# A two-layer hybrid backbone on eight cores: who moves the latents' transposes, tile order of heads, and channel transforms in one block

## The chip, the cores and the metric

The kernel runs on all 8 cores of one Trainium2 chip, each with its own share of the batch: four prompt sequences of 256 tokens and one latent sequence of 1024 tokens. The cores do not talk to each other. The metric is the device time of the slowest core, in microseconds.

## The reference

Two groups of tokens go through two layers. Each sub-layer modulates its input (shift, scale, gate from a condition) and ends in `x <- LN(alpha * x + gate * f(x * (1 + scale) + shift))`. Layer 0 is the even one, and the change lies in it:

```python
def even_mixer(h, w_in, q_g, k_g, w_out, ctx_kv):
    proj = h @ w_in
    f, q, k, v = jnp.split(proj, [...], axis=-1)
    q = rms_norm_head(q.reshape(b, s, N_HEADS, HEAD_DIM), q_g)
    k = rms_norm_head(k.reshape(b, s, N_KV_HEADS, HEAD_DIM), k_g)
    if ctx_kv is None:
        attn = block_attention(q, k, v)
    else:
        q = apply_axial_rope(q, ang_r, ang_c)
        k_lat = apply_axial_rope(k, ang_r, ang_c)
        keys = jnp.concatenate([k_lat, ctx_kv[0]], axis=1)
        vals = jnp.concatenate([v, ctx_kv[1]], axis=1)
        attn = block_attention(q, keys, vals)
    return jnp.concatenate([fourier_mix(f), attn], axis=-1) @ w_out, k, v
```

The Fourier mixer is a two-dimensional transform over the tokens and over groups of 64 channels, of which the real part is kept. Behind the mixer follows a feed-forward with a 3-tap convolution (d_ff 2816). Layer 1 has a gated convolution in place of attention and the same feed-forward.

## The kernel before, in words

Every engine has a program of its own, written out by hand in program order; an event that one engine raises and another waits for is a semaphore value. There is no scheduler: what stands behind a waiting instruction on an engine waits too. h = 0 is the prompt's half of the tokens (1024), h = 1 the latents'.

**Opening.** Slices of the modulation's weights (ada) are multiplied with the condition as they arrive, the prompt's tokens are modulated, and the f part of the projection of the prompt (`f_tile(0, ...)`) is made.

**`qkv_pass`, 16 tiles of 128 tokens**, g = 0 to 7 of the prompt, 8 to 15 of the latents. For tile g TensorE makes the q, k and v products (`qkv_tile`, 16 matmuls), a step of the Fourier transform over tokens (`dft_prompt` or `dft_sample`), for g > 7 also a channel transform of the prompt (`dft_channels(0, ...)`, three matmuls), the transposes of tile g-2 (`transposes`, six), and in tiles 4 to 7 two f tiles of the latents (`F1_AT`), all in bank 7. ScalarE (`qkv_tile`, `root`) copies q and k out (`q32`), squares them, takes the root of tile g-1 (Ln and Exp), copies v and the transform's results. VectorE sums the squares (`mean_square`), moves the transposes of tile g-2 out of PSUM (`move_transposed`), makes the heads of tile g-1 (`heads`: q and k times their root, in bf16, what the transposes read), and for latents applies the gains (`gains`) and the cosine half of the rotation (`rotate`). GpSimd does the q half of the prompt's heads, and for latents the sine products (two) and the sum (`rotate`, event `rt`). The latents' heads read that sum.

**`attention_prompt`, 16 units**: scores of unit u+2, values of u, turning back of u-1; ScalarE's exponential; VectorE's `normalise` and `put_back`. Between the units TensorE does what `FILL_AT` says in bank 6: the transposes of the latents' tiles 6 and 7, eight channel transforms of the latents, the last two modulation slices.

**`attention_sample`, 96 units** (8 jobs of 12 key tiles), between them the prompt's output projection (`output_part`), its gate and residual on VectorE (`output_half`, squares, sums), the slices of layer 1's modulation, and from unit 57 on the prompt's first norm: `total_sums`, `stats_half` (TensorE), `variance_half` (VectorE), `root_first` (ScalarE), eight `normalise_first` (VectorE), one in three units. `OUT_END` is 56. At the end of each job VectorE normalises (`normalise(1, ...)`), TensorE turns back, VectorE puts back (`put_back`), and the values of the next job wait for that, as they use the same bank.

**The rest**: feed-forward, projections, the convolution mixer, for both halves, one after the other.

What sets the order within a VectorE tile is this loop:

```python
            for g in range(16):
                h, i = divmod(g, 8)
                mean_square(h, i)
                if h == 1:
                    gains(i)
                if g > 1:
                    move_transposed((g - 2) // 8, (g - 2) % 8)
                if g > 0:
                    heads(g - 1)
                if h == 1:
                    rotate(i)
```

## Time and profile before

| what | us |
|---|---|
| median of 3 runs | 1526.58 (1526.19 to 1533.77) |
| the profiled execution, its own time | 1525.2 |
| its span on the slowest core | 1523.6 (all cores 1518.8 to 1523.6) |
| opening, until the products of tile 0 | 67 |
| prompt tiles, until the products of tile 8 | 118.77 |
| latents' tiles, until the transposes of tile 13 in tile 15 | 165.3 |
| the prompt's attention with its fills, until the latents' first scores | 203.8 |
| the latents' attention, until the first feed-forward | 335.1 |
| the rest | 1523.6 |

All stretches are of core 0. A row of the timeline gives start and duration of one or several instructions of a kind that lie together, and in brackets how long the engine had been idle and which engine ended that. PE is TensorE, DVE VectorE, ACT ScalarE, POOL GpSimd. TensorE's line L404 is every matmul, L454 the transposes of a tile; ScalarE's L862 and VectorE's L1120, L1126 and L1129 are helpers, so the shapes tell the operations apart.

### The profile page before, as it was taken

The numbers are of one execution on the slowest core, as the hardware profiler recorded it, in microseconds if no ns is written. First come the engines' busy times: TensorE is split into PE (matmuls) and PEld (weight loads), VectorE is DVE, ScalarE is ACT, GpSimd is POOL, SyncE is SP. The second block draws the span as 40 slices with busy tenths as digits, with TensorE's granted clock in tenths as the row PEclk, the third lists the DMA queues.
The fourth block names the chain that finished last, engine by engine and source line by source line (L and its number), as shares of the span: only waits on it lengthen the run. The fifth ranks groups of instructions, "written<-read, shape, count | busy, mean of one in ns | idle before, by whom it ended". The sixth has DMA issues, their size and how long they took to land.

```text
span 1523.6 us, 22245 instructions; the slowest of 8 cores (1518.8 to 1523.6 us)
## 1 busy us (share of the span) xinstructions
PE 1425.9 (94%) x8322; PEld 683.5 (45%) x8322; DVE 1057.3 (69%) x1127; ACT 655.4 (43%) x730; POOL 487.2 (32%) x385
## 2 busy tenths in 40 slices
PE   1789789889999999999999999999999999999996
PEld 0345444444444444444444444444444444444465
DVE  0267744588777697999524977977998525999557
ACT  0344578774444333555312423424555313444324
POOL 1135403203444432444331004005344332354322
PEclk9999889889999999999999999999999999999998
DMA  9967637976444533444544335334444533579202
GB/s 192 241 141 114 100 57 127 145 147 125 83 71 83 100 66 56 82 71 77 103 78 73 71 63 98 62 57 77 75 79 79 96 66 65 109 136 187 45 29 83
DMA packets 39769, 145.03 MB, mean 95 GB/s; under 512 B 5360, under 2 KB 9968, under 8 KB 39408
## 3 DMA queue, kind: packets, MB, share of 16 engines
q0 software_dynamic: 29584, 122.57, 47.2%
q1 hardware_dynamic: 10080, 21.05, 4.6%
q8 instruction: 68, 1.11, 0.3%
q14 instruction: 37, 0.30, 0.1%
HBM read 252.52 MB, written 9.44 MB: 172 GB/s over the span
## 4 chain that ended last, share of the span: by engine, by line
PE 85%; DVE 6%; DMA 4%; ACT 3%; issue 2%; POOL 0%; DVEq 0%; ACTq 0%; POOLq 0%
PE psall L404 84%; DMA slot<-w_ada 3%; DVE convr L1120 2%; DVE x L1120 1%; ACT convr L862 1%; DMA slot<-w_qkv 1%; ACT x L862 1%; DVE convr L1243 0%; DVE h L1126 0%; DVE x L1123 0%; DVE h L1129 0%; PE psall L711 0%; ACT rstd L862 0%; DVE x L1129 0%; ACT actr L862 0%
## 5 line engine op out<-in xcount | busy, mean ns | idle before, releaser
L404 PE MATMUL psall<-h,slot 128*128 128x512 bf16 x3840 | 843.5, 380 | 0.4 <-issue 0.4
L404 PEld LDWEIGHTS psall<-h,slot 128*128 128x128 bf16 x3840 | 372.0, 98 | 441.7 <-issue 3.8
L1123 DVE SCALAR_TENSOR_TENSOR convr<-psall,vec,convr 128x1023 f32<-128x1023 f32 (+1 forms) x352 | 447.2, 1280 | 70.0 <-ACT convr L862 51.1
L862 ACT ACTIVATE convr<-psall,vec 128x1024 f32<-128x1024 f32 x176 | 196.0, 1114 | 295.4 <-POOL actr L1675 152.3
L404 PE MATMUL psall<-actr,slot 128*128 128x512 bf16 (+1 forms) x1378 | 294.5, 376 | 2.4 <-DVE x L1123 2.4
L1123 DVE SCALAR_TENSOR_TENSOR x<-psall,dv,x 128x1024 f32<-128x1024 f32 (+2 forms) x88 | 86.9, 991 | 207.9 <-PE psall L404 207.8
L1675 POOL TENSOR_TENSOR actr<-convr 128x1024 bf16<-128x1024 f32 x88 | 208.4, 2368 | 26.5 <-ACT convr L862 23.0
L404 PEld LDWEIGHTS psall<-actr,slot 128*128 128x128 bf16 x1378 | 134.7, 98 | 160.8 <-issue 3.4
L862 ACT ACTIVATE convr<-x 128x1024 f32<-128x1024 f32 (+2 forms) x72 | 62.2, 866 | 265.2 <-DVE x L1123 256.7
L1657 POOL DMA_DIRECT2D slot<-w_up x88 | 51.3, 583 | 384.2 <-PE psall L404 373.9
L1120 DVE TENSOR_TENSOR x<-x,rstd 128x1024 f32<-128x1024 f32 (+2 forms) x160 | 168.0, 1068 | 3.0 <-ACT rstd L862 0.5
L1733 POOL TENSOR_TENSOR convr<-convr 128x1024 f32<-128x1024 f32 (+2 forms) x60 | 125.1, 2085 | 115.3 <-ACT convr L862 101.9
L862 ACT ACTIVATE x<-psall,negb 128x1024 bf16<-128x1024 f32 x112 | 120.7, 1116 | 21.7 <-PE psall L404 21.3
L862 ACT ACTIVATE convr<-convr 128x1024 f32<-128x1024 f32 (+1 forms) x120 | 99.3, 827 | 16.9 <-DVE convr L1123 15.2
L404 PE MATMUL psall<-slot,h 128*128 128x512 bf16 (+1 forms) x384 | 80.3, 366 | 15.3 <-DMA slot<-w_f 7.2
L404 PE MATMUL psall<-x 128*128 128x65 bf16 (+1 forms) x960 | 77.1, 248 | 9.4 <-ACT x L862 8.9
L862 ACT ACTIVATE convr<-psall 128x640 f32<-128x640 f32 (+2 forms) x56 | 39.2, 731 | 93.0 <-PE psall L404 77.4
L1120 DVE TENSOR_TENSOR convr<-convr,x 128x1024 f32<-128x1024 f32 (+5 forms) x60 | 62.9, 1048 | 6.6 <-DVE x L1123 2.0
L404 PEld LDWEIGHTS psall<-x 128*128 128x128 bf16 (+1 forms) x960 | 40.6, 101 | 59.6 <-issue 58.0
L862 ACT ACTIVATE h<-x,dv 128x1024 bf16<-128x1024 f32 x40 | 49.3, 1232 | 38.7 <-DVE x L1120 38.7
L404 PEld LDWEIGHTS psall<-slot,h 128*128 128x128 bf16 x384 | 37.7, 101 | 50.9 <-issue 25.6
L404 PE MATMUL psall<-actr,x 128*128 128x256 bf16 (+2 forms) x458 | 56.1, 281 | 0.1
(84 smaller groups left out, 749.2 us busy)
## 6 DMA issues: line engine op xcount, KB each, us to landing
slot<-w_up POOLq DMA_DIRECT2D x88, 512.0 KB, 5.6
slot<-w_ada POOLq DMA_DIRECT2D x32, 768.0 KB, 10.6
slot<-w_down POOLq DMA_DIRECT2D x25, 704.0 KB, 7.2
slot<-w_conv POOLq DMA_DIRECT2D x16, 768.0 KB, 7.5
x<-xT SPq DMA_DIRECT2D x16, 512.0 KB, 13.8
slot<-w_out POOLq DMA_DIRECT2D x16, 512.0 KB, 5.6
yT<-x SPq DMA_DIRECT2D x8, 512.0 KB, 5.7
x<-w_down POOLq DMA_DIRECT2D x5, 704.0 KB, 14.4
```

Of the source, the lines that this page charges most:

```text
L404: return pe.e.matmul(*a, **k)
L862: return act.e.activation(out=out, in_=in_, func=func, scale=scale, bias=bias)
L1120: return dve.e.tensor_tensor(out=out, in0=in0, in1=in1, op=op)
L1123: return dve.e.scalar_tensor_tensor(out=out, in0=in0, scalar=scalar, in1=in1, op0=op0, op1=op1)
L1657: pool.e.dma_start(out=slots[SLOT_OF[name]][:, 0:n], in_=src).then_inc(*C.inc("slot%d_in" % SLOT_OF[name], "w", *name))
L1675: return pool.e.tensor_tensor(out=out, in0=in0, in1=in1, op=ALU.mult)
L1733: pool.e.tensor_tensor(out=sacc[:, 0:n], in0=zsq[0][:, 0:n] if d == 1 else sacc[:, 0:n], in1=zsq[d % 2][:, 0:n], op=ALU.add).then_inc(*C.i ...
```

## The change

Transposes, heads and root of tile g-1 all stand in tile g. On TensorE the transposes of g-1 follow the transform step of g. On ScalarE the root of g-1 leads, ahead of the two copies of tile g. On VectorE the heads of g-1 lead, and the moves of the latents' transposes, but for the last tile's, are ScalarE's. The f tiles of the latents shift: one in tile 4, two in 5 and 6, three in 7. The eight channel transforms of the latents stand in one block behind tile 15, in banks 0 to 3, the last two slices and the last transposes behind the first two scores, and the prompt's attention has no fills and four banks instead of three. In the latents' attention `normalise` leads what VectorE does in the last unit of a job, and the second half of the first norm's statistics comes one unit later, its root and what follows three units later.

```diff
-F1_AT = {4: (0, 1), 5: (2, 3), 6: (4, 5), 7: (6, 7)}
+F1_AT = {4: ((), (0,)), 5: ((1,), (2,)), 6: ((3,), (4,)), 7: ((5,), (6, 7))}
...
-FILL_AT = {0: ("tr", 6), 2: ("ch", 0, 0), 3: ("ch", 0, 1), 5: ("ch", 1, 0), 6: ("ch", 1, 1), 8: ("ch", 2, 0),
-           9: ("ch", 2, 1), 11: ("ch", 3, 0), 12: ("ch", 3, 1), 14: ("tr", 7), 15: ("mod",)}
...
 # TensorE, qkv_pass
-                for n in F1_AT.get(g, ())[0:1]:
+                for n in F1_AT.get(g, ((), ()))[0]:
                     f_tile(1, n, 7)
...
-                if g > 1:
-                    transposes((g - 2) // 8, (g - 2) % 8)
-                for n in F1_AT.get(g, ())[1:]:
+                if g > 0:
+                    transposes((g - 1) // 8, (g - 1) % 8)
+                for n in F1_AT.get(g, ((), ()))[1]:
                     f_tile(1, n, 7)
...
 # TensorE, attention_prompt
+        def tiles_end():
+            for c in range(4):
+                dft_channels(1, c, 0, 2 * (c % 2))
+                dft_channels(1, c, 1, 2 * (c % 2) + 1)
+
+        def last_slices():
+            claim([6], ("modlast",))
+            for s in (14, 15):
+                ada_mms(0, s, bank(6)[:, 6 * s - 84:6 * s - 78], s == 14)
+
         def attention_prompt():
+            tiles_end()
             scores(0, 0, 0)
             scores(0, 1, 1)
+            last_slices()
+            transposes(1, 7)
             for u in range(16):
-                claim([prompt_bank(u)], ("attn", 0, u))
+                claim([4 + u % 4], ("attn", 0, u))
...
-                if u in FILL_AT:
-                    fill(*FILL_AT[u])
...
 # TensorE, attention_sample
-                if u in (OUT_END + 5, OUT_END + 8):
+                if u in (OUT_END + 5, OUT_END + 9):
                     stats_half(0 if u == OUT_END + 5 else 1)
...
 # ScalarE, qkv_tile and qkv_pass
             act.wait_ge("qkv", h, i)
+            if g > 0:
+                root((g - 1) // 8, (g - 1) % 8)
...
             activate(sq32, qk, AF.Square).then_inc(*C.inc("act_done", "sq", h, i))
-            if g > 0:
-                root((g - 1) // 8, (g - 1) % 8)
...
+        def move_transposed(i):
+            ptr = bank(4 + i % 2).bitcast(BF16)[:, 0:768].rearrange("p (m n) -> p m n", n=128)
+            act.wait_ge("tr", 1, i)
+            activate(qT[1][:, :, i * 128:(i + 1) * 128], ptr[:, 0:4, :], AF.Copy)
+            activate(kT[1][:, :, i * 128:(i + 1) * 128], ptr[:, 4:6, :], AF.Copy).then_inc(
+                *C.inc("act_done", "kT", 1, i))
...
                     fold_prompt(i // 2, i % 2)
+                    if i > 0:
+                        move_transposed(i - 1)
...
 # ScalarE, attention_prompt: the copies of the block, then
+            exponential(0, 0)
+            act.wait_ge("ada", 0, 15)
+            activate(mod[:, 0, 84:96], bank(6)[:, 0:12], AF.Copy).then_inc(*C.inc("act_done", "modlast"))
+            for u in range(1, 16):
+                exponential(0, u)
...
-                if u == OUT_END + 10:
+                if u == OUT_END + 13:
                     root_first()
...
 # VectorE, qkv_pass
+                if g > 0:
+                    heads(g - 1)
                 mean_square(h, i)
                 if h == 1:
                     gains(i)
-                if g > 1:
-                    move_transposed((g - 2) // 8, (g - 2) % 8)
-                if g > 0:
-                    heads(g - 1)
-                if h == 1:
                     rotate(i)
+                if 0 < g < 9:
+                    move_transposed(0, g - 1)
...
+            for c in range(2):
+                dve.wait_ge("bd", 1, c, 1)
+                b = bank(2 * c + 1)
+                cp(hh[1][:, c, 512:513], b[:, 0:1])
+                cp(hh[1][:, c, 513:1024], b[:, 511:0:-1]).then_inc(*C.inc("dve_done", "fo", 1, c, 1))
             heads(15)
+            move_transposed(1, 7)
...
 # VectorE, attention_sample
+                if u % 12 == 11:
+                    normalise(1, u // 12)
                 for d in range(8):
                     if u == OUT_DONE[d, 0] + 1:
                         output_half(d, 0)
...
-                if u in (OUT_END + 6, OUT_END + 9):
+                if u in (OUT_END + 6, OUT_END + 10):
                     variance_half(0 if u == OUT_END + 6 else 1)
-                at = u - OUT_END - 11
+                at = u - OUT_END - 14
...
-                if u % 12 == 11:
-                    normalise(1, u // 12)
```

Two places of the order of instructions. First VectorE in a latents' tile. Before, the reduction of the squares, the mean, the gain, the moves of the transposes (two copies), the heads (512 and 256 wide), the cosine product:

```order
L1243 TENSOR_REDUCE convr<-convr 128x10 [waits act_done]
L1126 TENSOR_SCALAR convr<-convr 128x10 [waits dve_done]
L1120 TENSOR_TENSOR convr<-convr 128x640
L1129 COPY x<-psall 128x4x128 [waits pe_done]
L1129 COPY x<-psall 128x2x128
L1120 TENSOR_TENSOR convr<-convr 128x512 [waits pool_done,act_done]
L1120 TENSOR_TENSOR convr<-convr 128x256
L1120 TENSOR_TENSOR convr<-convr 128x640 [waits dve_done]
```

Of the change, from the heads of one tile to those of the next:

```order
L1129 TENSOR_TENSOR convr<-convr 128x512 [waits pool_done,act_done,pe_done]
L1129 TENSOR_TENSOR convr<-convr 128x256
L1252 TENSOR_REDUCE convr<-convr 128x10 [waits act_done]
L1135 TENSOR_SCALAR convr<-convr 128x10 [waits dve_done]
L1129 TENSOR_TENSOR convr<-convr 128x640
L1129 TENSOR_TENSOR convr<-convr 128x640 [waits dve_done]
L1129 TENSOR_TENSOR convr<-convr 128x512 [waits pool_done,act_done,pe_done]
```

The copies are gone, and the heads, which wait for GpSimd's sum (`pool_done`), stand ahead of the next reduction and gain instead of behind them.

Then TensorE at the end of tile 15. Before, the transposes of tile 13, then at once the scores, the values of the first unit and the transposes of tile 14 as a fill:

```order
L454 MATMUL psall<-cbfs,convr 128x128 [waits dve_done]
L454 MATMUL psall<-cbfs,convr 128x128 x5
L404 MATMUL psall<-actr 128x256 x4
L404 MATMUL psall<-actr 128x256 [waits act_done]
L404 MATMUL psall<-actr 128x256 x3
L404 MATMUL psall<-actr 128x256 [waits act_done]
L404 MATMUL psall<-actr 128x256 x3
L404 MATMUL psall<-actr,x 128x65 x8
L454 MATMUL psall<-cbfs,convr 128x128 [waits dve_done]
L454 MATMUL psall<-cbfs,convr 128x128 x5
```

Of the change, from the last channel transform on, with the last slices (scT) and the transposes of tile 15 ahead of the units:

```order
L396 MATMUL psall<-actr,cbfs 128x511 [waits dve_done]
L396 MATMUL psall<-actr,cbfs 128x511
L396 MATMUL psall<-actr,cbfs 128x1
L396 MATMUL psall<-actr 128x256 [waits act_done]
L396 MATMUL psall<-actr 128x256 x3
L396 MATMUL psall<-actr 128x256 [waits act_done]
L396 MATMUL psall<-actr 128x256 x3
L396 MATMUL psall<-scT,slot 128x2 [waits slot1_in]
L396 MATMUL psall<-scT,slot 128x2 x23
L396 MATMUL psall<-scT,slot 128x2 [waits slot3_in]
L396 MATMUL psall<-scT,slot 128x2 x23
L446 MATMUL psall<-cbfs,convr 128x128 [waits dve_done]
```

What was spread over the sixteen units stands ahead of them, and every unit's values now wait behind the transposes of tile 15.

## Rows read from the trace of the kernel before

**Rows 1.** The page of the kernel before: the chain that ended last, by line.
```profile
PE psall L404 84%; DMA slot<-w_ada 3%; DVE convr L1120 2%; DVE x L1120 1%; ACT convr L862 1%; DMA slot<-w_qkv 1%; ACT x L862 1%; DVE convr L1243 0%; DVE h L1126 0%; DVE x L1123 0%; DVE h L1129 0%; PE psall L711 0%; ACT rstd L862 0%; DVE x L1129 0%; ACT actr L862 0%
```

**Rows 2.** Busy time by stretches: stretch, its us, busy us of each engine, TensorE's granted clock, DMA share, GB/s.
```profile
121.70:165.30 43.60, 42.27 (x386) 24.72 (x384) 36.91 (x57) 19.93 (x58) 27.73 (x26) 1.00 0.85 135
165.30:203.80 38.50, 25.25 (x316) 14.29 (x318) 23.73 (x70) 21.96 (x32) 6.66 (x8) 0.76 0.34 54
203.80:281.00 77.20, 73.77 (x887) 33.75 (x887) 33.60 (x58) 64.38 (x60) 23.62 (x18) 0.96 0.69 112
281.00:335.10 54.10, 41.13 (x624) 24.88 (x622) 39.87 (x50) 41.67 (x40) 5.73 (x10) 0.81 0.84 136
335.10:1523.60 1188.50, 1171.45 (x5586) 547.02 (x5582) 883.55 (x809) 471.58 (x464) 397.40 (x285) 0.99 0.46 83
```

**Rows 3.** Timeline, prompt tiles: start, duration, engine, line, operation, tiles, [idle before <- what ended it].
```profile
73.30 1.28 ACT L862 ACT_TABLE_LOAD   x1
...
90.37 2.29 PE L404 MATMUL psall<-slot,h 128*128 128x512 bf16 x5 [3.17 <-DVE h L1126]
...
96.03 4.49 PE L404 MATMUL psall<-slot,h 128*128 128x512 bf16 x24
...
101.73 6.21 PE L404 MATMUL psall<-slot,h 128*128 128x512 bf16 x32 [0.44 <-ACT actr L862]
...
106.42 1.30 ACT L862 ACTIVATE convr<-psall 128x640 f32<-128x640 f32 x2 [2.11 <-PE psall L404]
...
107.61 0.52 ACT L862 ACTIVATE convr<-convr 128x10 f32<-128x10 f32 x2
...
109.08 6.21 PE L404 MATMUL psall<-slot,h 128*128 128x512 bf16 x32 [0.37 <-ACT actr L862]
...
109.39 0.81 DVE L1120 TENSOR_TENSOR convr<-convr 128x640 f32<-128x640 f32 x1
...
110.77 1.17 DVE L1129 CAST convr<-actr 128x256 bf16<-128x256 f32 x1
```

**Rows 4.** Timeline, latents' tiles: tile 8's products, then the tiles 12 and 13.
```profile
118.77 2.76 PE L404 MATMUL psall<-slot,h 128*128 128x512 bf16 x16
...
147.29 1.30 ACT L862 ACTIVATE convr<-psall 128x640 f32<-128x640 f32 x2 [3.04 <-PE psall L404]
...
148.21 1.54 POOL L1701 TENSOR_TENSOR convr<-convr 128x640 f32<-128x640 f32 x1 [1.35 <-DVE convr L1120]
...
148.69 0.82 DVE L1243 TENSOR_REDUCE convr<-convr 128x10 f32<-128x640 f32 x1 [0.62 <-ACT convr L862]
...
149.70 0.82 DVE L1120 TENSOR_TENSOR convr<-convr 128x640 f32<-128x640 f32 x1
...
150.73 2.13 POOL L1675 TENSOR_TENSOR convr<-convr 128x320 f32<-128x320 f32 x2 [0.44 <-DVE convr L1120]
...
150.97 2.18 DVE L1120 TENSOR_TENSOR convr<-convr 128x512 bf16<-128x512 f32 x2
...
153.30 1.30 ACT L862 ACTIVATE convr<-psall 128x640 f32<-128x640 f32 x2 [3.10 <-PE psall L404]
```

**Rows 5.** Timeline, after the last tile: heads of tiles 14 and 15, and GpSimd.
```profile
168.99 2.65 DVE L1120 TENSOR_TENSOR convr<-convr 128x512 bf16<-128x512 f32 x1
...
169.37 1.72 POOL L1675 TENSOR_TENSOR convr<-convr 128x320 f32<-128x320 f32 x2
...
174.75 1.03 DVE L1120 TENSOR_TENSOR convr<-convr 128x512 bf16<-128x512 f32 x2 [1.85 <-ACT x L862]
```

**Rows 6.** Timeline, the prompt's attention: three exponentials back to back.
```profile
190.34 3.12 ACT L862 ACTIVATE x<-psall,negb 128x1024 bf16<-128x1024 f32 x3
```

**Rows 7.** Timeline, the latents' attention: waits in units 6, 24 and before the root.
```profile
215.12 0.74 PE L404 MATMUL psall<-scT,slot 128*128 128x2 bf16 x24 [0.49 <-DMA slot<-w_ada]
...
239.68 0.38 PE L711 MATMUL psall<-cbfs,convr 128*128 128x128 bf16 x4 [1.59 <-DVE convr L1120]
...
298.41 1.15 ACT L862 ACTIVATE rstd<-rstd,epsln 128x1024 f32<-128x1024 f32 x1 [3.32 <-DVE rstd L1123]
```

More of the change, by code:

```diff
@@ L331, in down_at @@
         return x0[:, DFF * (d - 2):DFF * (d - 1)]
-    def tr_bank(h, i):
-        return 6 if h == 1 and i >= 6 else 4 + i % 2
-    def prompt_bank(jb):
-        return (4, 5, 7)[jb % 3]
     def up_pair(c, part):
@@ L708, in turn_back @@
             nt = jobs_of(h)[jb][2] // 128
-            ot = bank(prompt_bank(jb) if h == 0 else value_bank(jb)).bitcast(BF16)
+            ot = bank(4 + jb % 4 if h == 0 else value_bank(jb)).bitcast(BF16)
             for t in range(nt):
@@ L929, in qkv_pass @@
                 if h == 0:
-                    for n in F1_AT.get(g, ())[0:1]:
+                    for n in F1_AT.get(g, ((), ()))[0]:
                         f_copy(1, n, 7)
@@ L1345, in put_back @@
             j, q0, nq, _ = jobs_of(h)[jb]
[L1346 removed]
+            b = 4 + jb % 4 if h == 0 else value_bank(jb)
             dve.wait_ge("ot", h, jb)
```

53 lines of the change are left out of this document (17 added, 36 removed).

## The prediction

> **What bounds the kernel now.** I read the page's chain of waits first [rows 1]: it runs through TensorE's matmuls for 84% of the span. So the kernel is long where TensorE works without a break, and a change can only gain or lose where TensorE waits. The table of busy time by stretches [rows 2] says where that is. From 335.1 us to the end TensorE is busy 1171.45 of 1188.5 us, and the change touches nothing there: whatever moves the moment 335.1 moves the end by the same. The latents' tiles (121.7 to 165.3) are nearly full, 42.27 of 43.6 us. The prompt's attention (165.3 to 203.8) is the hole: 25.25 us busy of 38.5, at a granted clock of 0.76. The latents' attention has a second hole at its end (281 to 335.1: 41.13 of 54.1). So the working below is three sums for three stages, plus small terms.
>
> In the timeline of a prompt tile [rows 3] the reader should see a chain from one engine to the next: ScalarE copies the tile's products (from 106.42), the root follows at 107.61, VectorE scales q at 109.39, GpSimd multiplies after that, and the cast of k ends at 111.94. TensorE does not feel it, as it transposes the tile before; it waits 0.37 us. A stretch of 32 matmuls (an f tile, the products of a tile, an f tile) takes it 6.21 us: by their columns 1.73, 2.60 and 1.73. In tile 4 it does wait, 3.17 us, for the modulated latents, and its next five matmuls take 2.29 us.
>
> In a latents' tile [rows 4] the pitch is 6.01 us (147.29 to 153.30 for the same two copies). VectorE bounds it: its heads (the two operations from 150.97, 2.18 us) end at 153.15, the copies of the next tile wait for that, and its reduction waits for the copies. GpSimd's rotation and sum run beside this and nobody waits for them.
>
> **Prompt tiles.** Now tile g transposes tile g-1, and TensorE's products of tile g+1 stand behind that. The chain, from the end of the products: 0.37 to ScalarE, which now does the root first (0.52), 0.10 to VectorE, then 2.55 from the start of VectorE's multiply to the end of the cast (109.39 to 111.94), 0.14 back: 3.68 us. Tiles 1 to 4 have 0.45 us of transform in the meantime and else nothing. The pitch is 3.68 + 0.33 (transposes) + 2.60 (products) = 6.6 us. The first root needs a table load (1.28 from 73.30 [rows 3]) and ended at 75.1; now it stands ahead of two copies that together take 1.30 us and ends at 73.8. The transposes of tile 0 are done 0.1 + 2.55 + 0.14 + 0.33 later, so the products of tile 2 start near 76.9; those of tile 5 three pitches and 2.35 us (one f tile, one slice of the modulation) later, 99.05. Before: 96.03. That is +3.0, though one f tile fewer is done. Tiles 5 and 6: 3.68 + 0.33 + 1.73 + 2.60 = 8.34 against 7.35 (109.08 less 101.73, the second f tiles of tiles 5 and 6), +2.0 together. Tile 7: +1.0 the same way, 1.73 for the f tile put there, and 1.1 because f tiles 6 and 7 now follow each other in one bank with a ScalarE copy (0.6 and its handovers) between them: +3.8. **Sum +8.8.** For TensorE's clock I add 2.0: after the wait of 3.17 us five matmuls took 2.29 us, where 1.73 for eight makes 1.08 for five, and tiles 2 to 4 now have a wait of about 3.1 us each. Bounds 0 and 6.
>
> **Latents' tiles.** Heads lead, so VectorE's queue is: heads of g-1, reduction, gain, rotation of g, and then it stands until the sum of g, on GpSimd, is done, since the next heads read it. That puts GpSimd into the loop: gain of g, rotation and sum on GpSimd, heads of g, reduction and gain of g+1. Heads: 1.03 where GpSimd stands still [rows 5], not the 2.18 beside it. Reduction to gain 1.01, gain 0.82 [rows 4]. Then VectorE's cosine product (0.81 and 0.17 of handover) and GpSimd's two sine products. In these rows the two take 2.13 us where VectorE works too, 1.72 where they had the way free [rows 5], while the first of VectorE's heads alone took 2.65, where both take 1.03 undisturbed. So such operations go one after the other, and I take 0.98 + 1.72 = 2.70. Sum on GpSimd 1.54, handover 0.15. Total **7.25 us a tile** against 6.01; bounds 6.7 (2.13 side by side) and 7.5. The Trainium skill, "SBUF — State Buffer", section "SBUF: two separate sides", says why: a VectorE operation with two SBUF inputs and a GpSimd operation hold the shared ports for a whole instruction, the loser blocks. By it the pitch is 7.25; without it 6.7 and the total 3.3 less. The trace agrees: 2.65 against less than 1.03.
>
> From the start of the products of tile 8 to the first heads of the loop is 12.3 us (2.60, then 3.54 until the prompt's last cast, 1.8 to the end of the gain, 2.70, 1.54 and handovers), six pitches are 43.5, and the transposes of tile 14 come 1.2 later: 57.0. Before, the transposes of tile 13, in the same place of tile 15, ended 46.5 us after the start of tile 8 (118.77 [rows 4] to 165.3): **+10.5**. ScalarE's moves of the transposes (two operations, some 0.9 us) cost nothing: it is busy 19.93 of 43.6 us. If that cover were gone they'd cost 7 us in all. VectorE loses the same copies (0.61) and gains no time by it, as it stands in a wait.
>
> **Prompt's attention.** Before: 38.5 us [rows 2]. After, from the transposes of tile 14: eight channel transforms (0.45 each) with ScalarE's and VectorE's copies, the last of them on ScalarE about 6.2 us later; the second pair of scores; the last two slices (1.35), and at 8 us the transposes of tile 15, whose heads had to wait a full pitch. The second exponential ends at 9.5. Then 14 exponentials at 1.04, what three back to back show [rows 6], 14.6 us. TensorE kept up with them. Last values, normalising and turning back 1.9. Total 26.1: **-12.4**. Bounds 24.5 (all of it closer together) and 29 (the clock at half for ten units, as it was for 18 of the 38.5 us by the mean of 0.76).
>
> **Latents' attention.** The last slices free their slots earlier, so the next ones' transfers start earlier; I take 0.5 for a short wait for them in the seventh unit [rows 7]: -0.5. The clock was at half at the start, behind the wait for the last slices (the mean of 0.96 over the 77.2 us up to 281 makes it 6 us; ScalarE's exponentials hide some): -1.2. Normalising leads now in units 23 and 59. The wait for it (1.59 us [rows 7]) goes, but the put-back, which the next values wait for, now stands behind some 3.4 and 2.4 us of VectorE work, which was ahead of the normalising: values of unit 24 start 0.5 later, of unit 60 0.3 later. What is late next is thus the put-back. The square root of the first norm moves three units back. ScalarE no longer stands 3.32 us before it. But the eight normalisations on VectorE start from the root, and from there on VectorE has one job after another almost to the end of the stage (39.87 us busy of 54.1, most of the rest ahead of the root). The second half of the statistics comes one unit later and the root about 1.9 us later than now, so this chain eats the gain: 0 (bounds -3.3 and +1.5). **Sum -0.9.**
>
> **Together:** 8.8 + 2.0 + 10.5 - 12.4 - 0.9 = +8.0 on the profiled execution's 1525.2 us, 1533.2; the median shown stands 1.4 above it, so **1534.6 us**, 0.52% slower. A measurement of this kernel can tell some 0.5%, 7.6 us, from no change, so the likeliest number lies on the line itself. Its own range is 1529 to 1540.
>
> **Rivals.**
> *TensorE's clock falls in every prompt tile and in some of the latents'.* For it: the wait of 3.17 us with matmuls at twice their time behind it. Against: the latents' tiles, with their short waits, are at 1.00 throughout. It decides if the products of tiles 2 to 4 take 5.2 instead of 2.6: +6 instead of +2, and a little more in the latents' tiles, **1541**. The Trainium skill, "TensorE: Matmul & The Clock Gate", section "HAM oscillation", tells of a kernel in which each tile waited and then started at the slow clock, every time. The wait of 3.17 us is the one place where this trace agrees. Chance 0.17.
> *GpSimd's products and VectorE's overlap after all* and handovers are shorter: pitch 6.7, tiles 5 to 7 cost half: **1526** to 1528, no change. For it: 2.13 beside VectorE's work. Chance 0.15.
> *The chain does not reach TensorE.* In place of my 3.68 us and 7.25 us the heads are ready when TensorE has done its own work of a tile (some 5.8 us in the latents' tiles: 6.01 times 42.27 over 43.6). It would need the loop through GpSimd to be 1.5 us shorter than its parts, or the sum of tile g-1 to be ready without the gain of g-1 having waited. Then 9 us of the latents' tiles and about 9 of the prompt's are not lost, and the attention's gain stands: **1516**. Against: each part of the loop is a row. For: the heads drop from 2.18 to 1.03, and the waits of VectorE for copies go. Chance 0.18.
> The change does what it says: the order of instructions shows heads first.
>
> **How the numbers follow.** Forecast 0.50, rivals 0.17, 0.15, 0.18. Of the forecast's half about 0.28 lies above 1534.2 and 0.22 between. Slower by over 0.5%: 0.28 + 0.17 = 0.45. Within: 0.22 + 0.15 = 0.37. Faster: 0.18. The range 1520 to 1544 takes in the forecast, the clock and the overlap, and leaves out most of the last rival and a few hundredths above.
>
> **What would show it.** Right: TensorE's transposes wait for VectorE or GpSimd in every tile, prompt tiles 5 and 6 at 8.3 us, latents' tiles at 7.2 with VectorE waiting for GpSimd's sum; the prompt's attention, from tile 14's transposes to the latents' first scores, 26 us; ScalarE free of the 3.3 us wait, and the feed-forward's start unmoved by it. Wrong: a latents' pitch under 6.2, heads that still take 2 us, or a start of the feed-forward below 335.

## The result and the profile after

The changed kernel takes 1536.5 us (median; 1535.07 to 1538.3), the kernel before on the same chip 1527.0. The ratio is 1.0061, 95% interval 1.0048 to 1.0075: slower by 0.6%, 9.5 us. Executions in which the cores of one die ran at a visibly lower clock are left out of all ratios of this document. The profiled execution of the changed kernel took 1535.07 us; its spans by core are 1529.1 to 1533.5, and its rows are of the slowest core, core 5, while those of before are of core 0. TensorE's matmuls are on L396 now, the transposes on L446, ScalarE's helper on L858, VectorE's on L1129 to L1138, GpSimd's sine products on L1681 and its sum on L1707.

Busy time by stretches (columns as in [rows 2]): the prompt's tiles from within the products of tile 0, the latents' tiles from the products of tile 8, the prompt's attention from the transposes of tile 14, the latents' attention, the rest:

```profile
66.86:131.42 64.56, 45.76 (x309) 25.93 (x308) 32.43 (x58) 27.11 (x66) 13.55 (x13) 0.92 0.52 129
131.42:189.08 57.66, 46.90 (x408) 27.00 (x405) 27.65 (x48) 28.31 (x80) 33.72 (x33) 0.97 0.64 112
189.08:215.21 26.13, 22.95 (x308) 13.21 (x310) 17.59 (x59) 21.29 (x29) 5.12 (x6) 0.87 0.68 113
215.21:346.33 131.12, 116.16 (x1510) 59.82 (x1509) 73.12 (x108) 106.27 (x98) 28.31 (x26) 0.88 0.69 112
346.33:1533.50 1187.17, 1170.61 (x5584) 546.31 (x5582) 883.88 (x809) 471.96 (x464) 397.87 (x285) 0.99 0.45 83
```

The hole of [rows 2] is closed: the prompt's attention takes 26.13 us with TensorE busy 22.95. But TensorE now idles 18.8 us in the prompt's tiles, before 8.6 (51.77 less 43.17 busy, from 67 to 118.77), and 10.8 in the latents', which were nearly full.

TensorE in the prompt's tiles, as a timeline; each row of six matmuls is the transposes of the tile before:

```profile
75.99 0.80 PE L446 MATMUL psall<-cbfs,convr 128*128 128x128 bf16 x6 [4.25 <-DVE convr L1138]
76.58 5.16 PE L396 MATMUL psall<-slot,h 128*128 128x512 bf16 x16
...
85.15 0.80 PE L446 MATMUL psall<-cbfs,convr 128*128 128x128 bf16 x6 [2.97 <-DVE convr L1138]
85.75 4.02 PE L396 MATMUL psall<-slot,h 128*128 128x512 bf16 x16
...
93.24 0.49 PE L446 MATMUL psall<-cbfs,convr 128*128 128x128 bf16 x6 [3.04 <-DVE convr L1138]
93.58 2.76 PE L396 MATMUL psall<-slot,h 128*128 128x512 bf16 x16
...
99.82 0.49 PE L446 MATMUL psall<-cbfs,convr 128*128 128x128 bf16 x6 [3.04 <-DVE convr L1138]
...
109.21 0.50 PE L446 MATMUL psall<-cbfs,convr 128*128 128x128 bf16 x6 [1.81 <-DVE convr L1138]
...
117.73 0.49 PE L446 MATMUL psall<-cbfs,convr 128*128 128x128 bf16 x6 [1.54 <-DVE convr L1138]
...
126.03 0.49 PE L446 MATMUL psall<-cbfs,convr 128*128 128x128 bf16 x6 [1.32 <-DVE convr L1138]
...
129.10 1.89 PE L396 MATMUL psall<-slot,h 128*128 128x512 bf16 x8 [0.84 <-ACT actr L858]
```

Every tile waits for VectorE's cast. The pitch of tiles 3 to 4 is 6.58 us (93.24 to 99.82), of tiles 5 to 7 8.52 and 8.30. The sixteen matmuls of tile 2's products take 5.16 us behind the wait of 4.25, those of tile 3 4.02; those of tile 4 take 2.76. The granted clock over these three is 0.53, 0.69 and 1.00.

VectorE in a latents' tile, with the start of the next, as a timeline:

```profile
166.23 1.03 DVE L1129 TENSOR_TENSOR convr<-convr 128x512 bf16<-128x512 f32 x2 [3.53 <-PE psall L396]
167.17 0.81 DVE L1252 TENSOR_REDUCE convr<-convr 128x10 f32<-128x640 f32 x1
168.09 0.17 DVE L1135 TENSOR_SCALAR convr<-convr 128x10 f32<-128x10 f32 x1
168.17 1.75 DVE L1129 TENSOR_TENSOR convr<-convr 128x640 f32<-128x640 f32 x2
...
173.45 1.03 DVE L1129 TENSOR_TENSOR convr<-convr 128x512 bf16<-128x512 f32 x2 [3.53 <-PE psall L396]
```

GpSimd in the same tile:

```profile
169.21 2.26 POOL L1681 TENSOR_TENSOR convr<-convr 128x320 f32<-128x320 f32 x2 [2.68 <-DVE convr L1129]
171.67 1.54 POOL L1707 TENSOR_TENSOR convr<-convr 128x640 f32<-128x640 f32 x1 [0.20 <-POOL convr L1681]
```

The pitch is 7.22 us, against 6.01 in [rows 4]. VectorE stands for 3.53 of it. The row names TensorE as the releaser, but TensorE had been done: the heads wait for three engines, and what ended 0.24 us before 173.45 is GpSimd's sum (171.67 + 1.54). So the loop is there: heads and reduction 1.94, gain 0.82 to 168.99, 2.68 to the start of the sum, 1.54, 0.24.

In the latents' attention TensorE's wait of 1.59 us for the normalisation in unit 24 [rows 7] is gone, and a wait for the put-back stands in its place:

```profile
252.49 0.64 PE L396 MATMUL psall<-x 128*128 128x65 bf16 x16 [2.16 <-DVE h L1138]
```

The end of this stage. VectorE's last operation of the first norm, then the normalising of the last job:

```profile
344.01 0.81 DVE L1135 TENSOR_SCALAR h<-x,dv 128x1024 bf16<-128x1024 f32 x1
344.74 0.16 DVE L1138 COPY mod<-psall 128x6 f32<-128x6 f32 x1
344.81 0.20 DVE L1349 RECIPROCAL convr<-psall 128x8 f32<-128x8 f32 x1
```

TensorE at the same place, and before:

```profile
343.04 0.40 PE L396 MATMUL psall<-x 128*128 128x65 bf16 x8 [0.61 <-ACT x L858]
345.95 0.58 PE L704 MATMUL psall<-cbfs,convr 128*128 128x128 bf16 x4 [2.51 <-DVE convr L1129]
...
334.88 0.38 PE L711 MATMUL psall<-cbfs,convr 128*128 128x128 bf16 x4 [1.32 <-DVE convr L1120]
```

ScalarE has its root (at 310.67, 1.14 us) directly behind an exponential: the wait of 3.32 [rows 7] is gone. But VectorE runs one job after another to 344.82, and TensorE waits 2.51 us at the end instead of 1.32. The stage took 131.12 us, before 131.3.

### The profile page after: what moved, and what is told of

It reads as the page before. It is cut to its first block, busy times and chain, and to the rows that moved or that the text cites. A ratio compares the mean times of both kernels' runs of the same rounds, so it can differ in the third digit from the quotient of the medians.

```text
span 1533.5 us, 22239 instructions; the slowest of 8 cores (1529.1 to 1533.5 us)
## 1 busy us (share of the span) xinstructions
PE 1426.7 (93%) x8322; PEld 684.1 (45%) x8322; DVE 1042.8 (68%) x1109; ACT 663.2 (43%) x748; POOL 489.4 (32%) x385
## 4 chain that ended last, share of the span: by engine, by line
PE 84%; DVE 6%; DMA 4%; issue 2%; ACT 2%; POOL 2%; DVEq 0%; ACTq 0%; POOLq 0%
PE psall L396 83%; DMA slot<-w_ada 3%; DVE x L1129 2%; DVE convr L1129 2%; DMA slot<-w_qkv 1%; POOL convr L1681 1%; ACT x L858 1%; POOL convr L1707 1%; DVE x L1132 0%; DVE convr L1138 0%; ACT convr L858 0%; DVE actr L1129 0%; PE psall L446 0%; PE psall L704 0%; DVE convr L1252 0%
## 5 line engine op out<-in xcount | busy, mean ns | idle before, releaser
L396 PE MATMUL psall<-h,slot 128*128 128x512 bf16 x3840 | 844.2, 380 | 0.0
L396 PEld LDWEIGHTS psall<-h,slot 128*128 128x128 bf16 x3840 | 372.4, 98 | 441.3 <-issue 4.0
L858 ACT ACTIVATE convr<-psall,vec 128x1024 f32<-128x1024 f32 x176 | 196.4, 1116 | 297.1 <-POOL actr L1681 152.2
L396 PE MATMUL psall<-actr,slot 128*128 128x512 bf16 (+1 forms) x1378 | 294.5, 376 | 2.4 <-DVE x L1132 2.4
L1681 POOL TENSOR_TENSOR actr<-convr 128x1024 bf16<-128x1024 f32 x88 | 208.4, 2369 | 26.5 <-ACT convr L858 23.0
L396 PEld LDWEIGHTS psall<-actr,slot 128*128 128x128 bf16 x1378 | 134.6, 98 | 160.8 <-issue 3.4
L858 ACT ACTIVATE convr<-x 128x1024 f32<-128x1024 f32 (+2 forms) x72 | 62.3, 867 | 263.1 <-DVE x L1132 252.3
L1129 DVE TENSOR_TENSOR x<-x,rstd 128x1024 f32<-128x1024 f32 (+2 forms) x160 | 168.1, 1068 | 2.7 <-ACT rstd L858 0.5
L858 ACT ACTIVATE x<-psall,negb 128x1024 bf16<-128x1024 f32 x112 | 121.2, 1119 | 24.0 <-PE psall L396 23.7
L858 ACT ACTIVATE convr<-convr 128x1024 f32<-128x1024 f32 (+1 forms) x120 | 99.4, 828 | 59.1 <-PE psall L396 38.4
L396 PE MATMUL psall<-slot,h 128*128 128x512 bf16 (+1 forms) x384 | 82.4, 373 | 12.3 <-DMA slot<-w_f 6.8
L396 PE MATMUL psall<-x 128*128 128x65 bf16 (+1 forms) x960 | 78.6, 251 | 11.6 <-ACT x L858 7.4
L1129 DVE TENSOR_TENSOR convr<-convr 128x640 f32<-128x640 f32 (+3 forms) x50 | 38.1, 775 | 57.7 <-ACT convr L858 33.6
L396 PEld LDWEIGHTS psall<-x 128*128 128x128 bf16 (+1 forms) x960 | 41.4, 102 | 62.5 <-issue 60.9
L1129 DVE TENSOR_TENSOR convr<-convr,x 128x1024 f32<-128x1024 f32 (+5 forms) x60 | 63.2, 1054 | 6.3 <-DVE x L1132 1.6
L858 ACT ACTIVATE h<-x,dv 128x1024 bf16<-128x1024 f32 x40 | 49.4, 1235 | 39.3 <-DVE x L1129 39.3
L858 ACT ACTIVATE convr<-psall 128x640 f32<-128x640 f32 (+2 forms) x56 | 38.3, 730 | 53.3 <-PE psall L396 52.4
L396 PEld LDWEIGHTS psall<-slot,h 128*128 128x128 bf16 x384 | 38.8, 104 | 49.1 <-issue 24.4
```

The source lines that it names most:

```text
L396: return pe.e.matmul(*a, **k)
L858: return act.e.activation(out=out, in_=in_, func=func, scale=scale, bias=bias)
L1129: return dve.e.tensor_tensor(out=out, in0=in0, in1=in1, op=op)
L1681: return pool.e.tensor_tensor(out=out, in0=in0, in1=in1, op=ALU.mult)
```

## The experiments

The same mark differs by up to 4 us between the cores of one execution, so all kernels are compared by stage. A stage is read from the timelines of all eight cores of the profiled execution, and the table gives the median of the eight, in us. The marks are ScalarE's copy of the products of tile 0, TensorE's transform in tile 8, ScalarE's copy of tile 15, the latents' first scores, the first feed-forward, the end. The third mark lies ahead of the transposes from which the prediction counted, about 3 us ahead of them in the change and at the same moment before. So the table books some 3 us less to the latents' tiles, and as much less to the gain behind them, than the prediction's terms do.

| kernel | ratio to before (95%) | prompt's tiles | latents' tiles | prompt's attention | latents' attention | rest |
|---|---|---|---|---|---|---|
| before | | 52.0 | 43.9 | 37.9 | 132.2 | 1186.7 |
| after | 1.0061 (1.0048 to 1.0075) | 65.7 | 52.1 | 29.0 | 132.1 | 1186.5 |
| e1_block_alone | 0.9951 (0.9934 to 0.9969) | 52.9 | 43.9 | 33.3 | 131.6 | 1188.2 |
| e2_norm_alone | 0.9997 (0.9980 to 1.0014) | 52.5 | 43.9 | 38.4 | 132.0 | 1188.9 |
| e3_latents_old_order | 1.0022 (1.0003 to 1.0041) | 65.5 | 41.1 | 31.0 | 132.7 | 1187.4 |
| e4_prompt_old_order | 0.9969 (0.9949 to 0.9989) | 52.7 | 51.8 | 29.2 | 131.7 | 1186.5 |
| e5_filler | 1.0035 (1.0022 to 1.0048) | 61.5 | 51.6 | 27.8 | 132.6 | 1186.5 |
| e6_sum_on_vectore | 1.0071 (1.0057 to 1.0084) | 65.5 | 48.4 | 31.1 | 131.2 | 1187.4 |
| e7_transposes_g2 | 0.9976 (0.9965 to 0.9987) | 52.3 | 48.5 | 32.5 | 132.3 | 1186.7 |
| e8_block_spread_banks | 0.9903 (0.9888 to 0.9918) | 52.8 | 40.7 | 26.7 | 130.5 | 1188.7 |
| e9_moves_alone | 0.9979 (0.9969 to 0.9990) | 51.8 | 40.7 | 37.3 | 132.7 | 1186.7 |
| e10_sum_spread_banks | 1.0048 (1.0030 to 1.0066) | 65.4 | 48.3 | 27.5 | 132.8 | 1187.0 |
| e11_spread_and_norm | 0.9899 (0.9884 to 0.9914) | 52.1 | 40.7 | 26.6 | 131.1 | 1188.2 |

By the stages the change costs 13.7 in the prompt's tiles and 8.2 in the latents', and gives 8.9 back in the prompt's attention. The rest, in which all kernels are the same program, scatters over 2.4 us from one profiled execution to another, so differences of a stage below 1 us are not read. The opening ahead of the first mark, again the same program, is not in the table: its median lies between 67.0 and 67.8 us in before, after and e1 to e4, and between 68.1 and 69.3 in e5 to e11. The table's differences of the change add up to 12.7 us where the times differ by 9.5, so a sum of stages is good to some 3 us only.

The latents' tiles and the prompt's attention must be read together. Their sum is 81.8 before and 81.1 after, so over both nothing is lost or won, and what is left of the change is the price in the prompt's tiles. That is no sign that the two stages' edits do nothing: with the latents' tiles in the old order (e3) the sum is 72.1. The block and ScalarE's moves give 9.7 us, and the order of the latents' tiles takes 9.0 of it.

### e1_block_alone

```diff
-FILL_AT = {0: ("tr", 6), 2: ("ch", 0, 0), 3: ("ch", 0, 1), 5: ("ch", 1, 0), 6: ("ch", 1, 1), 8: ("ch", 2, 0),
-            return (4, 5, 7)[jb % 3]
+            return 4 + jb % 4
         def attention_prompt():
+            tiles_end()
             scores(0, 0, 0)
             scores(0, 1, 1)
+            last_slices()
+            transposes(1, 6)
+            transposes(1, 7)
```

> The kernel before with only the block: eight channel transforms behind tile 15 in banks 0 to 3, first two scores, the last slices, the transposes of tiles 14 and 15, then sixteen units without fills in four banks. Tiles and first norm stay as before. Theory of the prediction (sum of -12.4 us for the prompt's attention): from the transposes of tile 13 (165.3) to the latents' first scores 27 to 28 us instead of 38.5, a little more than the 26.1 of the change, as the heads of tile 15 stand behind the rotation of tile 15 (they ended at 175.8 before) and TensorE waits for them ahead of the units; time 1515 to 1517. Rival (the stage is short in the change only because its last heads are early: with the tiles of before the units start late and the copies of the block push them further): 31 us or more, time 1520 or above.

1520.0 us. The stage is 33.3, not 27 to 28: the rival holds, and the block by itself is worth 4.6 us of this stage in the old order of tiles (by the ratio, 7.5 us of the whole, 4.7 to 10.1). TensorE in the block, as a timeline:

```profile
166.42 1.06 PE L402 MATMUL psall<-actr,cbfs 128*128 128x511 bf16 x6
...
170.09 0.59 PE L402 MATMUL psall<-actr,cbfs 128*128 128x511 bf16 x3 [0.87 <-ACT h L862]
174.50 2.78 PE L402 MATMUL psall<-actr,cbfs 128*128 128x511 bf16 x9 [3.81 <-DVE h L1132]
```

VectorE beside it:

```profile
169.77 3.92 DVE L1123 TENSOR_TENSOR convr<-convr 128x512 bf16<-128x512 f32 x3
173.60 1.41 DVE L1132 CAST h<-psall 128x1 bf16<-128x1 f32 x4
```

VectorE is to copy the first two mirrored transforms out of banks 1 and 3, but the heads of tile 14 and the cosine product of tile 15 stand ahead of these copies for 3.92 us, and TensorE waits 3.81 for a bank. Its next nine matmuls take 2.78 us at a granted clock of 0.50; the six at 166.42 took 1.06 at 1.00. In the change the heads of tile 14 are already done when the block begins, and the same wait is short:

```profile
192.41 1.51 PE L396 MATMUL psall<-actr,cbfs 128*128 128x511 bf16 x9 [0.24 <-DVE h L1138]
```

### e2_norm_alone

```diff
-                if u in (OUT_END + 5, OUT_END + 8):
+                if u in (OUT_END + 5, OUT_END + 9):
-                if u == OUT_END + 10:
+                if u == OUT_END + 13:
                     root_first()
-                at = u - OUT_END - 11
+                at = u - OUT_END - 14
...
+                if u % 12 == 11:
+                    normalise(1, u // 12)
                 for d in range(8):
```

> The kernel before with only the order of the first norm and of normalise in the latents' attention. Theory: the chain of eight normalisations on VectorE starts with the root and fills the rest of the stage, so the wait of ScalarE (3.3 us) goes and nothing is won: the first feed-forward starts at 335.1 to 336.5 and the time is 1527 to 1528.5. Rival (the wait of ScalarE was worth something): feed-forward at 332 to 334, time 1524 to 1526.

1526.53 us, 0.9997 of before; the stage is 132.0 against 132.2. Nothing, as expected for the time. Core 0's feed-forward began at 337.9, later than the 336.5 I allowed, but the median core shows no such loss.

### e3_latents_old_order and e4_prompt_old_order

For tiles above 8 (e3) or below 8 (e4) the order of before is put back into the changed kernel, on TensorE, ScalarE and VectorE; e4 also does the f tiles two by two again. Of e3 the part on VectorE:

```diff
-                if g > 0:
+                if 0 < g < 9:
                     heads(g - 1)
                 mean_square(h, i)
                 if h == 1:
                     gains(i)
+                if g > 8:
+                    heads(g - 1)
+                if h == 1:
                     rotate(i)
```

and of e4 the part on TensorE:

```diff
-                if g > 0:
+                if 1 < g < 9:
+                    transposes(0, g - 2)
+                if g > 7:
                     transposes((g - 1) // 8, (g - 1) % 8)
```

> The changed kernel with the latents' tiles in the order of before (heads behind reduction and gain, root behind the copies, transposes of tile g-2 in tile g); ScalarE still moves the transposes. Theory: GpSimd's sum is out of the loop, the pitch goes from 7.23 to about 5.8 to 6.0 us, seven or eight tiles give 10 to 11 us back and the late heads of tile 15 take some 1.5 us of it: 1526 to 1528. Rival (the pitch of 7.2 comes from TensorE's clock or from ScalarE's moves): pitch 6.6 or more, time 1532 or above.

> The changed kernel with the prompt's tiles in the order of before (f tiles two by two, transposes of tile g-2, root and heads trailing), latents' tiles as in the change. Theory: the prompt tiles' chain of root, multiply, cast and transposes comes off TensorE's path, its clock stays up in tiles 2 and 3, and the products of tile 8 start at 118.8 to 119.5 instead of 131.4, so the time is 1524 to 1526. Rival (the lost time is in the shift of the f tiles into tile 7 and the slower start of the latents' tiles, which stay): products of tile 8 at 123 or later, time 1528 or above.

e3 took 1530.5 us. The latents' tiles fall from 52.1 to 41.1, the 10 to 11 us expected, but the stage behind them rises by 2.0 and the time falls by 6 only, some 3 less than I had expected; most of that lies in the stages behind the tiles, whose sum is 3.5 higher. VectorE of core 0, as a timeline:

```profile
161.47 0.82 DVE L1257 TENSOR_REDUCE convr<-convr 128x10 f32<-128x640 f32 x1 [0.88 <-ACT convr L861]
...
167.19 0.82 DVE L1257 TENSOR_REDUCE convr<-convr 128x10 f32<-128x640 f32 x1 [0.88 <-ACT convr L861]
```

The pitch is 5.72 us. The latents' tiles' loss is gone, and the prompt's attention still keeps 6.9 of its 8.9 us of gain; the other 2.0 were the leading heads'. e4 took 1522.4 us: the prompt's tiles are at 52.7, and the time falls by 14, more than the 10.5 to 12.5 expected.

### e5_filler: how much of it is TensorE's clock

```diff
+                for k in range({1: 12, 2: 8, 3: 8, 4: 8}.get(g, 0)):
+                    mm(bank(7), hh[0][:, k % 8, 0:128], wslot("f", 0)[:, 0:512], start=k == 0, stop=False,
+                       skip_group_check=True)
                 if g > 0:
                     transposes((g - 1) // 8, (g - 1) % 8)
```

> The changed kernel with matmuls that compute nothing used (bank 7, 512 wide, 12 in tile 1 and 8 each in tiles 2, 3, 4) put between the transform and the transposes of these tiles, where TensorE waits 4.25, 2.97, 3.04 and 3.04 us. Theory (part of the prompt tiles' loss is TensorE's clock: products of tile 2 took 5.16 us and of tile 3 4.02 instead of 2.76): the products take 2.76 in every tile, and as they are a link of the chain those of tile 5 start about 3.7 us earlier and the products of tile 8 too: 1532.5 to 1534, against 1536.5 of the changed kernel. Rival (the slow products are not on the path, or the clock is low for another reason than the wait): products as slow as before or the same start of tile 8, time 1536 or above.

1533.0 us, in the range expected. TensorE's timeline, tiles 2 and 3, with the eight fillers at 82.43:

```profile
79.39 2.76 PE L396 MATMUL psall<-slot,h 128*128 128x512 bf16 x16
81.99 0.60 PE L396 MATMUL psall<-actr 128*128 128x256 bf16 x4
82.43 1.89 PE L396 MATMUL psall<-slot,h 128*128 128x512 bf16 x8
85.56 0.49 PE L446 MATMUL psall<-cbfs,convr 128*128 128x128 bf16 x6 [1.24 <-DVE convr L1141]
85.89 2.76 PE L396 MATMUL psall<-slot,h 128*128 128x512 bf16 x16
```

More work and less time: the products of tiles 2 to 4 take 2.76 us each at a granted clock of 1.00 (from 72 to 99 us it is 1.00, in the change 0.81), the pitch is 6.50 (79.06, the transposes ahead of these rows, to 85.56), and the prompt's tiles are 4.2 us shorter. That is what the clock costs there; the other 9.5 of the 13.7 stay with the clock up, and are the chain.

### e6_sum_on_vectore and e10_sum_spread_banks: the loop through GpSimd

```diff
                     gains(i)
                     rotate(i)
+                    rotated(i)
...
-            pool.e.tensor_tensor(out=rt1, in0=rt1, in1=rt2, op=ALU.add).then_inc(...)
```

> The changed kernel with the rotation's sum on VectorE, behind its cosine product, instead of on GpSimd (1.54 us there, about 0.8 for an operation of this shape on VectorE). Theory (the latents' pitch is the loop gain, GpSimd's sine products, sum, heads, reduction): pitch 7.23 less 1.54 and its handovers plus 0.82, about 6.4 to 6.5 us, and 5 us less in all: 1531 to 1532. Rival (the pitch is set by the transposes of tile g-1 behind ScalarE and TensorE, or by the number of operations on VectorE, which gets one more): 7.2 us or more, no gain.

VectorE in e6:

```profile
166.93 0.82 DVE L1129 TENSOR_TENSOR convr<-convr 128x640 f32<-128x640 f32 x1 [1.72 <-POOL convr L1687]
167.99 1.03 DVE L1129 TENSOR_TENSOR convr<-convr 128x512 bf16<-128x512 f32 x2 [0.24 <-DVE convr L1129]
...
173.41 0.82 DVE L1129 TENSOR_TENSOR convr<-convr 128x640 f32<-128x640 f32 x1 [1.72 <-POOL convr L1687]
```

The pitch is 6.48 us, inside the 6.4 to 6.5 worked out: the loop is shown. The latents' tiles win 3.7 us. Yet the time was 1538.9, not the 1531 to 1532 expected, and no gain: the prompt's attention took 31.1 instead of 29.0. TensorE in the block:

```profile
194.48 2.77 PE L396 MATMUL psall<-actr,cbfs 128*128 128x511 bf16 x9 [2.79 <-DVE h L1138]
```

VectorE's copies now stand behind the sum, and the wait of 0.24 in the change is 2.79. The other 1.6 us of the 3.7 are not explained; they are within what a sum of stages can tell. The next kernel has the same edit and the block of e8.

> The kernel with the rotation's sum on VectorE, with the block in eight banks, six of its copies on ScalarE and the last two on VectorE. Theory (in the kernel with the sum on VectorE the gain of the pitch, 0.75 us a tile, was given back ahead of the prompt's attention, where TensorE stood 3 us longer, because VectorE's first two copies of the block are queued behind the last rotation's sum, which waits for GpSimd): the first scores come 6 to 8 us after the last tile's copies instead of 10.8, and 3 to 5 us are won in all: 1533 to 1535. Rival (the 3 us are the heads of tile 15 or the clock, which this does not touch): first scores at 10 or later, 1538 or above.

The stage is 27.5 us, with the first scores 6.63 behind the last copies instead of 10.79 in e6 and 7.79 in the change: this part of the gain had been given back behind VectorE's queue. The time, 1534.45, is in the range expected and its ratio 0.2% below that of e6, but the two intervals overlap, and so does that of the change: the stages show this gain, the times do not yet.

### e7_transposes_g2: which edit costs what

```diff
-                if g > 0:
-                    transposes((g - 1) // 8, (g - 1) % 8)
+                if g > 1:
+                    transposes((g - 2) // 8, (g - 2) % 8)
```

> The changed kernel with only the place of the transposes undone: those of tile g-2 in tile g on TensorE (and their moves), while root and heads of tile g-1 still lead in tile g, f tiles as changed, the transposes of tile 14 ahead of the block. Theory: in the prompt's tiles the price is the place of the transposes, as TensorE waits there for the chain root, multiply, cast; so they come back to their time of before and tile 15's copies come 12 to 13 us earlier; in the latents' tiles the price is the leading heads, so the pitch stays 7.2. Time 1523 to 1525. Rival for the latents (the pitch comes from the transposes of g-1): pitch 6 and time 1514 to 1516. Rival for the prompt (heads that lead cost by themselves): tile 8 later than in the kernel before by 5 us or more.

With the transposes go their moves, and those of tile 14 stand ahead of the block. 1524.1 us, as expected. The prompt's tiles are back at 52.3 with root and heads still leading: there the whole price is the place of the transposes. The latents' pitch stays; VectorE of core 5, as a timeline:

```profile
167.53 1.03 DVE L1131 TENSOR_TENSOR convr<-convr 128x512 bf16<-128x512 f32 x2 [3.53 <-PE psall L396]
...
174.74 1.03 DVE L1131 TENSOR_TENSOR convr<-convr 128x512 bf16<-128x512 f32 x2 [3.52 <-POOL convr L1709]
```

It is 7.21 us without the transposes of g-1, and the second row names GpSimd's sum: the pitch is the heads' place. The stage is 48.5, 3.6 less than in the change, but the prompt's attention is 3.5 longer, and the two together are 81.0 as in the change (81.1). So over the two stages the transposes' place costs nothing, and the 9.0 us between the change and e3 are the leading root and heads.

### e8, e9 and e11: a version that beats both

e9 is the kernel before with ScalarE moving the transposes of the latents' tiles 0 to 5. e8 adds a block laid out for the old order; e11 adds the first norm's order to e8. The block of e8, shown against that of e1:

```diff
+CH_BANK = {(0, 0): 0, (0, 1): 1, (1, 0): 4, (1, 1): 2, (2, 0): 3, (2, 1): 6, (3, 0): 7, (3, 1): 5}
...
-                dft_channels(1, c, 0, 2 * (c % 2))
-                dft_channels(1, c, 1, 2 * (c % 2) + 1)
+                dft_channels(1, c, 0, CH_BANK[c, 0])
+                dft_channels(1, c, 1, CH_BANK[c, 1])
...
+            transposes(1, 6)
+            transposes(1, 7)
             turn_back(0, 15)
...
 # VectorE; ScalarE copies c = 0 to 2
-            for c in range(2):
-                dve.wait_ge("bd", 1, c, 1)
+            dve.wait_ge("bd", 1, 3, 0)
```

> The kernel before with ScalarE moving the latents' transposes and with a block laid out for the tiles' order of before: the eight channel transforms in eight different banks, six of their copies on ScalarE and only the last two on VectorE, the transposes of tiles 14 and 15 behind the last unit of the prompt's attention. Theory (in the block alone TensorE waited 3.81 us because VectorE's copies of the first mirrored transforms stood behind the heads of tile 14 and the cosine product, and its clock fell to half behind that wait): the first scores come 4.5 us after the last tile's copies instead of 11.1, and the latents' first scores 25 to 27 us after them instead of 33.3; the latents' tiles take 5.7 us instead of 6.0, 2 us less; time 1510 to 1513. Rival (the units are bound by the half clock at their start whatever stands ahead): 31 us or more, 1517 or above.

> The kernel before with only ScalarE moving the transposes of the latents' tiles 0 to 5. Theory: in the order of before VectorE bounds the latents' tiles (its queue has no gap but the wait for the squares), so the two copies (0.61 us) leave its loop and the pitch goes from 6.01 to 5.46 us as in the kernel with the spread block; seven tiles, 3.5 to 4 us less in all: 1522.5 to 1524. In the changed kernel the same edit gave nothing, since VectorE stood in a wait. Rival (the short pitch belongs to something else in that kernel): 6.0 us, 1526 to 1528.

> The kernel with the spread block and the tiles of before, with the first norm's order of the change as well. Theory: as on the kernel before, no difference that can be measured, since VectorE's eight normalisations fill the rest of the stage from the root on: stage of the latents' attention 130 to 132 us, time 1511.5 to 1515. Rival (ScalarE's wait of 3.3 us counts once the rest is faster): 127.5 to 129 us and 1510 or below.

e8's profiled execution took 1512.75 us, its ratio is 0.9903. TensorE at the end of its tiles:

```profile
156.24 2.76 PE L403 MATMUL psall<-slot,h 128*128 128x512 bf16 x16
...
161.96 2.76 PE L403 MATMUL psall<-slot,h 128*128 128x512 bf16 x16
164.56 1.89 PE L403 MATMUL psall<-actr 128*128 128x512 bf16 x8
166.28 0.60 PE L403 MATMUL psall<-x,cbfs 128*128 128x508 bf16 x3
166.75 0.49 PE L453 MATMUL psall<-cbfs,convr 128*128 128x128 bf16 x6
167.08 3.79 PE L403 MATMUL psall<-actr,cbfs 128*128 128x511 bf16 x24
170.80 0.39 PE L403 MATMUL psall<-actr 64*128 64x256 bf16 x4
```

The 24 matmuls of the block take 3.79 us without a wait, and the stage 26.7. The first scores came 5.84 us after the last copies, not 4.5: I had left out the transform steps of tile 15 that stand between. TensorE's tiles have no wait any more and a pitch of 5.72 (156.24 to 161.96), its own work. e9 alone is 0.9979, 3.2 us: 1524.7 us, just above the 1522.5 to 1524 expected. Its latents' tiles take 40.7; VectorE's pitch is the 5.46 expected, and TensorE's 5.72 is now the longer. e11 is 0.9899, not to be told from e8. Between banks, owners of the copies and the later transposes e8 does not tell apart. These are the fastest versions tried, 0.99 of before and 1.6% below the changed kernel (0.9903 / 1.0061).

## Why the prediction held, and where it did not

**The sum** was +8.0 and the change is +9.5 us (1536.5 less 1527.0); 1534.6 was forecast, on the line between no change and slower, and it fell on the slow side, inside the likeliest case's own range. By the prediction's own marks, in the slowest core of each profiled execution, the terms are +12.7 (forecast 10.8), +11.1 (10.5), -12.4 (-12.4) and -0.2 (-0.9), together +11.2. The rest, the same program, came out 1.3 shorter, which no term had: that the sum fell as near as it did owes something to luck. The step that missed is the clock's.

**Prompt tiles, the chain.** Held. Pitch 6.6 against 6.58, tiles 5 and 6 8.34 against 8.52 and 8.30, products of tile 2 at 76.9 against 76.58; +8.8 against the 9.5 that e5 leaves for it. e7 shows that it is the place of the transposes alone.

**Prompt tiles, the clock.** The step "for TensorE's clock I add 2.0" was mis-sized: 4.2 by e5. I scaled one short stretch behind one wait, five matmuls. Tile 2's sixteen products ran nearly all at half speed and tile 3's partly, and both are links of the chain. The rival with 5.2 in each of the tiles 2 to 4 was nearly right for tile 2 (5.16) and wrong for tile 4 (2.76, behind a wait of 3.04): 5.16, at a granted clock of 0.53, is close to 1.2 GHz throughout, and 2.76, at 1.00, is 2.4 GHz. These are the rows of core 5. On cores 2 and 7 tile 3's products take 2.76, and what follows the wait of tile 4 is slow instead: on core 7 eight matmuls take 3.62 there, on core 5 1.89. What the Trainium skill tells of ("TensorE: Matmul & The Clock Gate", section "HAM oscillation"), that every tile starts slow, this trace shows on core 5 for two of the prompt's tiles and one of the latents', not for each.

**Latents' tiles.** Held, pitch 7.25 against 7.22, part by part: heads 1.03, 2.68 for cosine and sine products against 2.70, sum 1.54. But 2.68 and the rival's 2.13 are not the same thing: the 2.68 hold two handovers (0.22 and 0.20) and 2.26 for GpSimd's two sine products. Of these the first takes 1.44 us, with VectorE's cosine product beside it for 0.71, and the second, alone, 0.85. So GpSimd's operation lost 0.58 of the 0.71 us that it shared. The section "SBUF: two separate sides" of the Trainium skill's page "SBUF — State Buffer" has such operations one after the other, and the trace agrees. With 2.13 and the same handovers the pitch would have been 7.1 by estimate and not 6.7: that rival's price was worked out too low, and it would hardly have shown. The whole was 0.7 longer (57.7 against 57.0). Tile 10's products ran slow, at a granted clock of 0.62, behind a wait shorter than any in the prompt's tiles 1 to 4:

```profile
145.10 0.49 PE L446 MATMUL psall<-cbfs,convr 128*128 128x128 bf16 x6 [1.96 <-DVE convr L1129]
...
146.04 4.45 PE L396 MATMUL psall<-slot,h 128*128 128x512 bf16 x16
```

e6 and e7 show the loop from both sides. No run takes ScalarE's moves alone out of the change. The reason that they gain nothing was good for this order only: in the order of before they are worth 3.2 us (e9).

**Prompt's attention.** The number, 26.1, was met: 26.13, with the transposes of tile 15 at 7.4 us where 8 was forecast. What I read into it was not: I booked -12.4 to the block, and expected e1 to keep nearly all of it. In the order of before the same block wins 4.6 us of the stage. What failed is the unspoken premise that VectorE is free for its copies of the block. In the change it is, since the heads lead (a wait of 0.24, in e1 3.81). In small part the latents' tiles' loss and this gain are the same heads, done earlier: e3 puts them back, and wins 11.0 in the tiles and loses 2.0 behind them. e8 and e10, with these copies moved, take 26.7 and 27.5; they change banks and owners at once, and e8 the transposes' place too, so they do not tell which of these does it.

**Latents' attention.** -0.9 forecast, -0.1 measured, within the scatter. The mechanism is in the rows: the put-back is what unit 24 waits for (2.16 in place of 1.59), the root's wait is gone, and the chain of eight normalisations fills VectorE to 344.82, so that the last job's normalising comes late and TensorE waits 2.51. e2 agrees. The -0.5 and the -1.2 at the start of the stage were not measured apart.

## What to carry to other kernels

Before putting a step behind the work of the tile before, follow the chain that it then waits for across all engines: a lag of two tiles hid a chain of 3.7 us that a lag of one laid open in every tile. A block that frees one engine must be laid out so that none of its copies stands in the queue of another engine behind something slow; here other banks, other owners of the copies and later transposes together made the difference between 4.6 and 11.2 us. Where one stage's gain is another's loss, test each edit in the other order of tiles as well, since its worth changes with what is queued ahead of it.

## What the runs showed of the hardware

- Useless matmuls made the kernel faster by 0.26% (1.0061 to 1.0035): 36 of 512 columns, in waits of 3 to 4 us, kept the granted clock up for what came behind (1.00 from 72 to 99 us, against 0.81). The two intervals just touch; the stage is 4.2 us shorter.
- A wait of 3 us is followed by slow matmuls in some tiles and not in others: products behind 2.97 us took 4.02, behind 3.04 they took 2.76, and which tile is slow differs from core to core. The wait of 1.96 us was followed by products of over 4.2 us on six of the eight cores, and of 2.76 at most on the other two.
- Of two sine products on GpSimd the one beside a VectorE operation with two SBUF inputs took 1.44 us, the other 0.85.
- The same program in the last 1187 us took 1186.5 to 1188.9 (medians of eight cores) in different profiled executions.
